# Conditioning products straight from the fp32 weights: no split, five raw pairs, fourteen split slots

## Chip, cores, metric

The kernel runs on the 8 cores of one Trainium2 chip. Each core computes its share of the tokens with the same weights. The metric is the device time of the slowest core in microseconds.

## The reference

One encoder layer is applied to a prompt of 2048 tokens and to 8 running streams of 16 tokens; D = 1024, D_FF = 2816, all fp32. Cut to what matters:

```python
mod = silu(c) @ w_ada + b_ada                  # c: one vector a request group; w_ada 1024 x 6144
sh1, sc1, gt1, sh2, sc2, gt2 = split(mod, 6)
h = rms_norm(x, g_pre_mix) * (1 + sc1) + sh1
q, k, v, glu_a, glu_b, gate_att, gate_conv = split(h @ w_in)
y_att = window_attention(q, k, v) @ w_o_attn
y_conv = silu(layer_norm(causal_dwconv(glu_a * sigmoid(glu_b), 31 taps))) @ w_pw
merged = sigmoid(gate_att) * y_att + sigmoid(gate_conv) * y_conv
x = x + gt1 * rms_norm(merged @ w_out, g_post_mix)
h2 = rms_norm(x, g_pre_ffn) * (1 + sc2) + sh2
f = (gelu(causal_dwconv(h2 @ w_gate, 3 taps)) * (h2 @ w_up)) @ w_down
x = x + gt2 * rms_norm(f, g_post_ffn)
```

## The kernel before

**Units.** All weights are cut into 160 units of 1024 x 128 (8 blocks of 128 x 128, 512 KB each) in one fixed order, STREAM. 48 of them belong to w_ada: ("ada", part, k) with part 0 to 5 for sh1, sc1, gt1, sh2, sc2, gt2 and k for the 128 features. The parts 0 and 1 come first, between the first input units; 2, 4 and 3 are strewn among the input, att, pw and out units (for instance unit 62 is ("ada", 4, 6), 67 and 69 are ("ada", 3, 0) and (3, 1), 71 is (3, 2), 74 and 76 are (3, 3) and (3, 4), 83 is (3, 7)); the 8 of part 5 are units 86 to 93. Then 22 gate and 22 up units and 22 down units follow.

**Path of a unit.** SyncE loads units in pairs (pair n holds units 2n and 2n + 1) into a ring of RAW_PAIRS buffers `raw`; before it loads pair n it waits until both units of pair n - RAW_PAIRS have been split. ScalarE writes the fp16 high part `w_hi` into a split slot (`high_parts`, line 806; seven high parts are cast by VectorE, line 1030), and GpSimd (line 509) or VectorE (line 1033) the bf16 rest `w_lo = raw - w_hi`. TensorE multiplies high x high, high x low and low x high: 24 matmuls for a whole tile of 128 output features (line 527). A conditioning unit takes 16 matmuls with 4 moving columns, fp16 (line 553), since the two conditioning vectors are kept as high and low parts, `cond4`.

**Order.** Every engine runs its own program in a fixed order with semaphores between them. ScalarE calls `high_parts(last)` at points of its program, with a lead of LEAD = 10 units ahead of the tile it reads next (12 at the pw tiles and in the MLP), and does nothing else until those units have landed and been cast. VectorE does the same with `vector_lows`. TensorE goes through: token sums, four groups of four conditioning units (EARLY = 4), each followed by what of the first six input tiles its features allow (`first_tiles`); input tiles with attention items behind them (`attention_behind`: scores at tile t, transposes two tiles later, output three later); the att tiles (`mix`); the convolution's mean (line 730), the last four input tiles, between them the token sums and the spread of the LayerNorm; the pw tiles; the out tiles; the units of part 5 with the post norm's token sums and spread (lines 569 and 580) between them; then the MLP and the down projection. `late_products(u)` does the conditioning units that follow unit u in STREAM. `coefficients` (VectorE) adds bias and gain once TensorE's count `ada_mm` is reached.

**VectorE in between.** 124 taps of the 31-tap convolution (lines 1209 and 1212) fill VectorE while tiles and attention go on; ScalarE does the softmax's exp and the copies, squares and tanh of the norms (line 929 and its neighbours), and casts `merged` (line 944) as soon as VectorE has added a tile.

## Time and profile before

| | |
|---|---|
| device time, median of 3 runs | 566.53 us (566.27 to 567.15) |
| profiled execution, span of the slowest core | 568.7 us (the eight cores 559.8 to 568.7) |
| TensorE, VectorE, ScalarE, GpSimd busy | 412.9, 451.3, 267.8, 263.0 us |
| matmul records; VectorE, GpSimd instructions | 3773; 738, 119 |
| loads of weights | 80 pairs of 1024 KB |

The busy times are those of the slowest core in the profiled execution; its own time is its span, and the device time that is measured without the profiler stands above it. An engine's idle time matters only where it is on the chain that ended last. The granted TensorE clock has two levels, 1.0 (2.4 GHz) and 0.5 (1.2 GHz).

### The profile page before, as it was taken

Reading aid. Unit: us, or ns where it says so; the run is one execution under the profiler, and the core shown is the slowest. Engines: PE = TensorE matmul, PEld = TensorE weight load, DVE = VectorE, ACT = ScalarE, POOL = GpSimd, SP = SyncE. Lnnn points to the kernel's source line nnn. Section 1 sums busy time; section 2 is a strip of 40 time slices with the busy share of each in tenths; the row PEclk is TensorE's granted clock in tenths of the full one; section 3 lists DMA queues with packets and bytes.
Section 4 is the critical chain, followed back from the end, with each engine's and each line's share of the span. In section 5 each row is a group of like instructions: output and inputs, shape, how many; then the busy total and the mean of one; then the engine's idle time right before and its main releaser. Section 6 shows DMA issues by size and latency. Waiting matters only on the chain.

```text
span 568.7 us, 9519 instructions; the slowest of 8 cores (559.8 to 568.7 us)
## 1 busy us (share of the span) xinstructions
PE 412.9 (73%) x3773; PEld 324.7 (57%) x3773; DVE 451.3 (79%) x738; ACT 267.8 (47%) x549; POOL 263.0 (46%) x119
## 2 busy tenths in 40 slices
PE   4256599407774992797974669988888899399893
PEld 4234386305562772585854457766666677288682
DVE  2799879999999899789897977888888878612404
ACT  3537267214462552683635544555555565713300
POOL 0346849905553482555447633555555544312101
PEclk9999799856897896798895678999999989599895
DMA  8876576435323035445487306544444435325202
GB/s 215 273 262 216 194 252 206 165 111 186 120 104 149 10 140 196 175 159 218 153 288 229 141 1 205 191 150 153 162 156 152 148 103 178 111 83 133 39 1 79
DMA packets 15197, 88.23 MB, mean 155 GB/s; under 512 B 3216, under 2 KB 4496, under 8 KB 4912
## 3 DMA queue, kind: packets, MB, share of 16 engines
q1 hardware_dynamic: 15008, 87.47, 45.0%
q8 instruction: 30, 0.49, 0.3%
q14 instruction: 15, 0.12, 0.1%
q10 hardware_dynamic: 144, 0.14, 0.1%
HBM read 86.14 MB, written 1.54 MB: 154 GB/s over the span
## 4 chain that ended last, share of the span: by engine, by line
DVE 64%; PE 14%; ACT 9%; DMA 7%; issue 5%; SPq 0%; DVEq 0%; ACTq 0%
DVE conv_words L1212 17%; PE banks L527 10%; DVE w_lo L1033 7%; DVE conv_words L1460 6%; DMA raw<-in_w 4%; ACT w_hi L806 4%; DVE conv_words L1462 4%; DVE acc L1379 3%; DMA xres<-in_x 3%; DVE shared L1442 2%; DVE h_words L1407 2%; DVE merged_words L1259 2%; DVE h_words L1177 2%; PE banks L580 2%; DVE merged_words L1353 1%
## 5 line engine op out<-in xcount | busy, mean ns | idle before, releaser
L509 POOL TENSOR_TENSOR w_lo<-raw,w_hi 128x1024 bf16<-128x1024 f32 x108 | 259.9, 2422 | 265.3 <-ACT w_hi L806 265.2
L527 PE MATMUL banks<-h_words,w_hi 128*128 128x276 f16 (+3 forms) x1184 | 233.0, 298 | 36.8 <-DVE up_shift L1472 15.6
L806 ACT ACTIVATE w_hi<-raw 128x1024 f16<-128x1024 f32 x153 | 155.5, 1046 | 57.1 <-DMA raw<-in_w 57.0
L527 PE MATMUL banks<-h_words,w_lo 128*128 128x276 f16 (+3 forms) x592 | 176.2, 298 | 0.0
L527 PEld LDWEIGHTS banks<-h_words,w_hi 128*128 128x128 f16 x1184 | 118.4, 103 | 77.1 <-issue 23.0
L1212 DVE SCALAR_TENSOR_TENSOR conv_words<-glu,cst,conv_words 128x304 f32<-128x304 f32 x120 | 105.1, 942 | 0.0
L527 PE MATMUL banks<-shared,w_hi 128*128 128x272 f16 x352 | 65.7, 291 | 12.7 <-DVE shared L1442 10.2
L1033 DVE TENSOR_TENSOR w_lo<-raw,w_hi 128x1024 bf16<-128x1024 f32 x52 | 68.5, 1330 | 7.2 <-ACT w_hi L806 6.9
L527 PEld LDWEIGHTS banks<-h_words,w_lo 128*128 128x128 bf16 x592 | 60.6, 102 | 17.3
L527 PE MATMUL banks<-shared,w_lo 128*128 128x272 f16 x176 | 51.2, 291 | 0.0
L1460 DVE TENSOR_SCALAR conv_words<-conv_words,cst 128x274 f32<-128x274 f32 x22 | 36.9, 1677 | 15.6 <-ACT conv_words L990 15.6
L527 PEld LDWEIGHTS banks<-shared,w_hi 128*128 128x128 f16 x352 | 35.6, 102 | 21.5 <-DVE shared L1442 11.0
L1379 DVE TENSOR_TENSOR acc<-acc,gated 128x274 f32<-128x274 f32 (+1 forms) x18 | 16.2, 899 | 37.1 <-ACT gated L1011 37.0
L998 ACT ACTIVATE conv_words<-conv_words 128x274 f32<-128x274 f32 x22 | 9.5, 431 | 60.6 <-DVE conv_words L1462 60.5
L553 PE MATMUL banks<-cond,w_hi 128*128 128x4 f16 x384 | 24.0, 166 | 11.5 <-DVE mod L1062 7.7
L553 PEld LDWEIGHTS banks<-cond,w_hi 128*128 128x128 f16 x384 | 23.1, 100 | 13.0 <-POOL w_lo L509 8.2
L671 PE MATMUL banks<-cst,merged_words 128*128 128x128 f32 x20 | 4.2, 345 | 34.4 <-DVE merged_words L1259 34.4
L527 PE MATMUL banks<-merged_words,w_hi 128*128 128x274 f16 x128 | 25.4, 300 | 4.0 <-DVE shared L1363 4.0
L553 PE MATMUL banks<-cond,w_lo 128*128 128x4 f16 x384 | 23.7, 165 | 0.0
L527 PE MATMUL banks<-att,w_hi 128*128 128x274 f16 x128 | 22.9, 280 | 1.0 <-DVE att L1272 1.0
L1462 DVE SCALAR_TENSOR_TENSOR conv_words<-conv_words,cst 128x274 f32<-128x274 f32 x44 | 22.2, 504 | 1.6
L671 PEld LDWEIGHTS banks<-cst,merged_words 128*128 128x128 f32 x20 | 2.7, 171 | 35.6 <-DVE merged_words L1259 35.6
(168 smaller groups left out, 548.5 us busy)
## 6 DMA issues: line engine op xcount, KB each, us to landing
raw<-in_w SPq DMA_DIRECT2D x80, 1024.0 KB, 6.4
xres<-in_x SPq DMA_DIRECT2D x2, 800.0 KB, 13.7
out_y<-xres SPq DMA_DIRECT2D x3, 272.0 KB, 2.2
cst<-in_consts SPq DMA_DIRECT2D x1, 485.0 KB, 4.9
out_y<-xres ACTq DMA_DIRECT2D x1, 136.0 KB, 2.0
out_y<-xres SPq DMA_DIRECT2D x1, 136.0 KB, 3.6
bias_s<-merged_words SPq DMA_DIRECT2D x8, 5.0 KB, 4.7
out_kp<-kk SPq DMA_DIRECT2D x1, 64.0 KB, 7.4
```

The lines of the kernel that those rows point to most:

```text
L509: nc.gpsimd.tensor_tensor(w_lo[:, SLOT[u]], raw_unit(u), w_hi[:, SLOT[u]], ALU.subtract)\
L527: ins = pe.matmul(out, a[:, SLOT[u], wk, :], moving[:, xpart, k0 + n, cols], start=start and n == part == 0, stop=stop and n == len(tiles) ...
L553: ins = pe.matmul(out, a[:, SLOT[u], kt, :], cond4[:, kt, :], start=kt == 0 and a is w_hi, stop=kt == KD - 1 and a is w_lo)
L580: ins = pe.matmul(psum[:, ROWS[kind], at[c]:at[c] + width], ones[0:width, :], diag[0:width, c, 0:width], start=True, stop=True)
L806: act.activation(w_hi[:, SLOT[u]], raw_unit(u), ACT.Copy).then_inc(hi_done, 1)
L1033: dve.tensor_tensor(w_lo[:, SLOT[u]], raw_unit(u), w_hi[:, SLOT[u]], ALU.subtract).then_inc(lo_vector, 1)
L1177: dve.scalar_tensor_tensor(out=h[:, 1, k, 0:S0], in0=hx[:, k, 0:S0], scalar=mod[:, 0, k, 0:1], in1=h[:, 0, k, 0:S0], op0=ALU.add, op1=ALU. ...
L1212: ins = dve.scalar_tensor_tensor(out=out, in0=src, scalar=tap, in1=out, op0=ALU.mult, op1=ALU.add)
L1259: dve.tensor_tensor(rows(keys, nr), rows(keys, nr), over_keys(total, keys), ALU.mult).then_inc(probs, 1)
L1379: ins = dve.tensor_tensor(total, sq[:, 0, 0:n] if k == 1 else total, sq[:, k, 0:n], ALU.add)
L1460: own.link(dve.tensor_scalar(gconv, src, tap, fconv_b[:, i:i + 1], ALU.mult, ALU.add))
L1462: ins = dve.scalar_tensor_tensor(out=gconv, in0=src, scalar=tap, in1=gconv, op0=ALU.mult, op1=ALU.add)
```

## The change

The 48 conditioning units are no longer split. TensorE multiplies the fp32 block in `raw` with the fp32 `cond_silu`, 8 matmuls with 2 moving columns a unit. The raw buffer of such a unit is released when TensorE has done its product (`ada_mm`) instead of when it has been split. The ring has five pairs instead of four, the split parts have 14 slots instead of 16. `coefficients` reads 2 columns a feature instead of 4 and does one add a part. In the opening TensorE takes the next group of conditioning units before the second half of a group's tile products, and the spread follows group 0; the conditioning units behind the first three out tiles now stand ahead of those tiles.

```diff
--- before.py
+++ after.py
@@ -102,14 +102,19 @@
 DONE_ORDER += [u for u in range(UNITS) if u not in DONE_ORDER]
 USED = {u: n + 1 for n, u in enumerate(DONE_ORDER)}
 
-RAW_PAIRS = 4
-SLOTS = 16
+RAW_PAIRS = 5
+SLOTS = 14
+
+
+def split(u):
+
+    return STREAM[u][0] != "ada"
 
 
 def split_slots():
 
     held, slot, before = [None] * SLOTS, {}, {}
-    for u in range(UNITS):
+    for u in filter(split, range(UNITS)):
         s = min(range(SLOTS), key=lambda n: -1 if held[n] is None else USED[held[n]])
         slot[u], before[u], held[s] = s, held[s], u
     return slot, before
@@ -121,11 +126,6 @@
 def low_by_vector(u):
 
     kind, *n = STREAM[u]
-    if kind == "ada":
-        part, k = n
-        if part < 2:
-            return part == 1 or k in (0, 4)
-        return k % (4 if part == 2 else 2) == 1
     if kind == "in":
         return n[0] == 3
     return kind in ("pw", "out", "up", "down") and n[0] % 2 == 1 and (kind, n[0]) != ("up", 1)
@@ -137,11 +137,11 @@
 
 
 def highs_by_act(u):
-    return sum(not whole_by_vector(v) for v in range(u + 1))
+    return sum(split(v) and not whole_by_vector(v) for v in range(u + 1))
 
 
 def lows(u, by_vector):
-    return sum(low_by_vector(v) == by_vector for v in range(u + 1))
+    return sum(split(v) and low_by_vector(v) == by_vector for v in range(u + 1))
 
 
 
@@ -194,7 +194,7 @@
 NORMS = {"pre": (0, XC, XC // 4), "var": (1, DC, DC // 4), "post": (2, MC, 69), "ffn": (3, MC, 69),
          "end": (4, FC, FC // 4)}
 
-ADA_COL = {0: 0, 1: 32, 2: 64, 4: 96, 3: 128, 5: 160}
+ADA_COL = {0: 0, 1: 16, 2: 32, 4: 48, 3: 64, 5: 80}
 TOKEN_COL = 504
 
 
@@ -301,8 +301,6 @@
         coefs_done = sb("coefs_done", [P, 1])
         cond_tanh = sb("cond_tanh", [P, KD, 2])
         cond_silu = sb("cond_silu", [P, KD, 2])
-        cond4 = sb("cond4", [P, KD, 4], F16)
-        ada_sum = sb("ada_sum", [P, 3, KD, 2])
         mod = sb("mod", [P, 6, KD, 2])
         ln_b_half = sb("ln_b_half", [P, CT])
 
@@ -411,9 +409,7 @@
         def wait_used(eng, u):
 
             kind, n = STREAM[u][0], STREAM[u][-1]
-            if kind == "ada":
-                eng.wait_ge(ada_mm, sum(name[0] == "ada" for name in STREAM[:u + 1]))
-            elif kind in ("att", "pw"):
+            if kind in ("att", "pw"):
                 eng.wait_ge(mm, TILE["mix_att" if kind == "att" else "mix_conv", 2 * n + 1] + 1)
             elif kind == "down":
                 ends = [(KD * v + KD - 1) % FT == FT - 1 for v in range(n + 1)]
@@ -424,10 +420,14 @@
             else:
                 eng.wait_ge(mm, TILE[STREAM[u]] + 1)
 
-        def wait_raw_and_slot(eng, u):
+        def wait_raw(eng, u):
 
             n = u // 2
             eng.wait_ge(w_in[n % RAW_PAIRS], 16 * (n // RAW_PAIRS + 1))
+
+        def wait_raw_and_slot(eng, u):
+
+            wait_raw(eng, u)
             if SLOT_BEFORE[u] is not None:
                 wait_used(eng, SLOT_BEFORE[u])
 
@@ -443,7 +443,7 @@
 
         def ada_columns(part, k0, k1):
             at = ADA_COL[part]
-            return psum[:, ADA_EARLY if part < 2 else ADA_LATE, at + 4 * k0:at + 4 * k1]
+            return psum[:, ADA_EARLY if part < 2 else ADA_LATE, at + 2 * k0:at + 2 * k1]
 
         def raw_unit(u):
             return raw[:, u // 2 % RAW_PAIRS, u % 2]
@@ -464,7 +464,10 @@
                 if n >= RAW_PAIRS:
 
                     for u in (2 * (n - RAW_PAIRS), 2 * (n - RAW_PAIRS) + 1):
-                        wait_low(sp, u)
+                        if split(u):
+                            wait_low(sp, u)
+                        else:
+                            sp.wait_ge(ada_mm, sum(not split(v) for v in range(u + 1)))
                 sp.dma_start(raw[:, n % RAW_PAIRS].rearrange("p u k c -> p (u k c)"), w[n, :, :])\
                   .then_inc(w_in[n % RAW_PAIRS], 16)
                 if n == 0:
@@ -503,7 +506,7 @@
             nc.gpsimd.tensor_copy(glu[:, :, GP:GP + TAPS - 1], const("conv_hist")).then_inc(staged, 1)
 
             for u in range(UNITS):
-                if not low_by_vector(u):
+                if split(u) and not low_by_vector(u):
 
                     pool.wait_ge(hi_done, highs_by_act(u))
                     nc.gpsimd.tensor_tensor(w_lo[:, SLOT[u]], raw_unit(u), w_hi[:, SLOT[u]], ALU.subtract)\
@@ -541,7 +544,7 @@
             def ada_product(u):
 
                 _, part, k = STREAM[u]
-                wait_low(pe, u)
+                wait_raw(pe, u)
                 if part == 0 and k % 2 == 0 and k > 0:
 
                     pe.wait_ge(mod_ready, k // 2)
@@ -549,9 +552,7 @@
                     pe.wait_ge(mod_ready, EARLY + part - 3)
                 out = ada_columns(part, k, k + 1)
                 for kt in range(KD):
-                    for a in (w_hi, w_lo):
-                        ins = pe.matmul(out, a[:, SLOT[u], kt, :], cond4[:, kt, :],
-                                        start=kt == 0 and a is w_hi, stop=kt == KD - 1 and a is w_lo)
+                    ins = pe.matmul(out, raw_unit(u)[:, kt, :], cond_silu[:, kt, :], start=kt == 0, stop=kt == KD - 1)
                 ins.then_inc(ada_mm, 1)
 
             def late_products(u):
@@ -618,18 +619,23 @@
 
 
 
-            for g in range(EARLY):
+            def early_products(g):
                 for k in (2 * g, 2 * g + 1):
                     for part in (0, 1):
                         ada_product(UNIT["ada", part, k])
-                if g == 0:
-                    spread("pre")
-                else:
+
+            early_products(0)
+            spread("pre")
+            for g in range(EARLY):
+                if g > 0:
                     if g == EARLY - 1:
 
                         pe.wait_ge(bias_read, 1)
                     pe.wait_ge(h_ready, 2 * g)
                     first_tiles(range(2 * g - 2, min(2 * g, OUTER)), 0, 2 * g)
+                if g < EARLY - 1:
+                    early_products(g + 1)
+                if g > 0:
                     pe.wait_ge(h_ready, 2 * g + 2)
                     first_tiles(range(min(2 * g, OUTER)), 2 * g, 2 * g + 2)
 
@@ -755,9 +761,9 @@
                         if k == KD - 1:
                             ins.then_inc(mm, 1)
 
-            tiles_by_features([("out", m) for m in range(3)], merged, MC, mg_lo, 0)
             for m in range(3):
                 late_products(UNIT["out", m])
+            tiles_by_features([("out", m) for m in range(3)], merged, MC, mg_lo, 0)
             for m in range(3, KD):
                 whole_tile(TILE["out", m], UNIT["out", m], merged, slice(0, MC)).then_inc(mm, 1)
                 late_products(UNIT["out", m])
@@ -801,7 +807,7 @@
 
                 while highs[0] <= min(last, UNITS - 1):
                     u = highs[0]
-                    if not whole_by_vector(u):
+                    if split(u) and not whole_by_vector(u):
                         wait_raw_and_slot(act, u)
                         act.activation(w_hi[:, SLOT[u]], raw_unit(u), ACT.Copy).then_inc(hi_done, 1)
                     highs[0] += 1
@@ -1037,7 +1043,7 @@
             def vector_lows(last):
 
                 while lowed[0] <= min(last, UNITS - 1):
-                    if low_by_vector(lowed[0]):
+                    if split(lowed[0]) and low_by_vector(lowed[0]):
                         low(lowed[0])
                     lowed[0] += 1
 
@@ -1050,17 +1056,11 @@
             def coefficients(parts, k0, k1, count, ready=None):
 
                 dve.wait_ge(ada_mm, count)
-                products = []
                 for n, part in enumerate(parts):
-                    p4 = ada_columns(part, k0, k1).rearrange("p (k n) -> p k n", n=4)
-                    products.append(p4)
-                    own.mark(dve.tensor_tensor(ada_sum[:, n, k0:k1, :], p4[:, :, 2:4],
-                                               const("b_ada")[:, part, k0:k1].unsqueeze(2)
-                                               .broadcast_to([P, k1 - k0, 2]), ALU.add))
-                own.wait()
-                for n, part in enumerate(parts):
-                    ins = dve.tensor_tensor(mod[:, part, k0:k1, :], products[n][:, :, 0:2],
-                                            ada_sum[:, n, k0:k1, :], ALU.add)
+                    ins = dve.tensor_tensor(mod[:, part, k0:k1, :],
+                                            ada_columns(part, k0, k1).rearrange("p (k n) -> p k n", n=2),
+                                            const("b_ada")[:, part, k0:k1].unsqueeze(2)
+                                            .broadcast_to([P, k1 - k0, 2]), ALU.add)
                     if n < len(parts) - 1:
                         own.mark(ins)
                 mods[0] += 1
@@ -1116,9 +1116,7 @@
             dve.wait_ge(tanh_ready, 1)
             own.link(dve.scalar_tensor_tensor(out=cond_silu[:, :, :], in0=cond_tanh[:, :, :], scalar=1.0,
                                               in1=const("cond"), op0=ALU.add, op1=ALU.mult))
-            own.link(dve.tensor_scalar(cond4[:, :, 0:2], cond_silu[:, :, :], 0.5, None, ALU.mult))
-            dve.scalar_tensor_tensor(out=cond4[:, :, 2:4], in0=cond_silu[:, :, :], scalar=0.5, in1=cond4[:, :, 0:2],
-                                     op0=ALU.mult, op1=ALU.subtract).then_inc(cond_ready, 1)
+            dve.tensor_scalar(cond_silu[:, :, :], cond_silu[:, :, :], 0.5, None, ALU.mult).then_inc(cond_ready, 1)
 
             own.mark(dve.tensor_scalar(sinks_neg[:, 0:4], const("sinks"), -1.0, None, ALU.mult))
             own.mark(dve.tensor_scalar(sinks_neg[:, 4:5], const("sinks_s"), -1.0, None, ALU.mult))
```

## Rows read from the trace of the kernel before

**Rows 1.** The page: span, and its busy time of each engine.

```profile
span 568.7 us, 9519 instructions; the slowest of 8 cores (559.8 to 568.7 us)
...
PE 412.9 (73%) x3773; PEld 324.7 (57%) x3773; DVE 451.3 (79%) x738; ACT 267.8 (47%) x549; POOL 263.0 (46%) x119
```

**Rows 2.** The page: chain that ended last, shares by engine.

```profile
DVE 64%; PE 14%; ACT 9%; DMA 7%; issue 5%; SPq 0%; DVEq 0%; ACTq 0%
```

**Rows 3.** Source views of the split lines: duration ns min/median/max; idle time until.

```profile
L806 ACT ACTIVATE w_hi<-raw x153: 1038/1041/1117, 10.3 to 529.2; 128x1024 f16<-128x1024 f32 x153
...
  DMA raw<-in_w: 57.0, 14
...
L1033 DVE TENSOR_TENSOR w_lo<-raw,w_hi x52: 1209/1218/3147, 11.4 to 539.8; 128x1024 bf16<-128x1024 f32 x52
...
L509 POOL TENSOR_TENSOR w_lo<-raw,w_hi x108: 2115/2326/6589, 21.3 to 529.4; 128x1024 bf16<-128x1024 f32 x108
```

**Rows 4.** Timelines of VectorE and GpSimd, 83 to 128 us: start, us.

```profile
83.63 36.92 DVE L1212 SCALAR_TENSOR_TENSOR conv_words<-glu,cst,conv_words 128x304 f32<-128x304 f32 x28
120.47 1.21 DVE L1033 TENSOR_TENSOR w_lo<-raw,w_hi 128x1024 bf16<-128x1024 f32 x1
121.61 2.75 DVE L1212 SCALAR_TENSOR_TENSOR conv_words<-glu,cst,conv_words 128x304 f32<-128x304 f32 x6
...
84.36 30.06 POOL L509 TENSOR_TENSOR w_lo<-raw,w_hi 128x1024 bf16<-128x1024 f32 x13 [3.91 <-ACT w_hi L806]
```

**Rows 5.** Timeline of TensorE, 139.5 to 143 us: a tile, a conditioning unit.

```profile
139.55 0.41 PE L527 MATMUL banks<-h_words,w_hi 128*128 128x274 f16 x2
...
142.37 0.17 PE L553 MATMUL banks<-cond,w_hi 128*128 128x4 f16 x1
...
142.42 0.16 PE L553 MATMUL banks<-cond,w_hi 128*128 128x4 f16 x1
```

**Rows 6.** Timelines of TensorE: fp32 records of lines 597, 569 and 580, and tiles.

```profile
5.70 7.04 PE L597 MATMUL banks<-cst 128*64 128x32 f32 x128 [5.70 <-DMA cst<-in_consts]
...
21.62 1.50 PE L569 MATMUL banks<-ones,acc 128*100 128x1 f32 x8 [8.88 <-DVE acc L1151]
...
44.39 0.46 PE L527 MATMUL banks<-h_words,w_lo 128*128 128x304 f16 x1
...
56.04 0.29 PE L527 MATMUL banks<-h_words,w_lo 128*128 128x304 f16 x1
...
237.84 0.71 PE L569 MATMUL banks<-ones,acc 128*76 128x1 f32 x8 [2.10 <-DVE acc L1320]
...
243.43 0.94 PE L580 MATMUL banks<-diag,ones 76*128 76x76 f32 x7
...
307.40 1.48 PE L580 MATMUL banks<-diag,ones 69*128 69x69 f32 x6
```

**Rows 7.** Windows: busy of PE, PEld, DVE, ACT, POOL, granted clock, DMA.

```profile
131.00:184.00 53.00, 37.57 (x324) 27.65 (x324) 51.90 (x82) 23.82 (x63) 27.22 (x13) 0.85 0.38 136
302.00:321.00 19.00, 11.20 (x165) 9.41 (x166) 15.26 (x29) 10.29 (x21) 12.60 (x6) 0.50 0.65 216
```

**Rows 8.** Source view of the load of raw.

```profile
DMA to landing us min/median/max: 4.8/6.4/21.5
```

**Rows 9.** Timeline of ScalarE, 216 to 312 us.

```profile
245.26 0.54 ACT L929 ACTIVATE conv_words<-conv_words,cst 128x304 f32<-128x304 f32 x1
...
257.19 0.43 ACT L944 ACTIVATE merged_words<-gated 128x274 f16<-128x274 f32 x1 [1.37 <-DVE gated L1368]
```

**Rows 10.** Chains, 226:262 and 300:312 us; one wait of TensorE.

```profile
238.54 4.49 PE banks L527 x24
...
304.21 1.11 PE banks L569 x8
...
306.90 1.99 PE banks L580 x8
...
PE banks L527 <- DVE w_lo L1033: 2.4, 1, 2.4
```

## The prediction

> **What bounds the kernel now.** First the page: VectorE is busy 451.3 us of 568.7, TensorE 412.9, GpSimd 263.0 [rows 1], and the chain that ended last is 64% VectorE and 14% TensorE [rows 2]. VectorE is the bound, but not evenly. Next the helpers' own lines: the change takes 48 of 160 units out of the split, and the lines give 1.04 us for a high part on ScalarE, 1.22 us for a low part on VectorE when nothing disturbs it, 2.33 us for one on GpSimd [rows 3]. Then the timeline of the first taps of the causal convolution: while GpSimd makes 13 low parts in 30.06 us, VectorE gets through 28 taps in 36.92 us; without GpSimd 6 taps take 2.75 us, 0.45 us each [rows 4]. (36.92 - 28 x 0.45) / 13 = 1.9 us: a GpSimd low part costs VectorE 1.9 us while it taps. The profiled execution spans 568.7 us against a median of 566.5 us for the runs (0.4% more); I make the sum against 568.7 and add the difference to 566.5. About 0.2% of the time can be told from no change.
>
> **What the fp32 product costs.** Today a conditioning unit is 16 fp16 matmuls that start 0.025 us apart [rows 5]: 0.4 us. After, it is 8 fp32 matmuls with 128 weight columns and 2 moving ones. The trace has none with 2 moving columns, but its fp32 matmuls appear as two records each, and the nearest are the ones of line 580, also with 128 weight columns. At 1.2 GHz six such records take 1.48 us with a last one of 0.42 us: (1.48 - 0.42) / 5 = 0.21 us each; at the full clock seven take 0.94 us with a last one of 0.275: 0.11 us each [rows 6]. Line 569, with one moving column, shows that the moving side sets nothing: 100 weight columns cost (1.50 - 0.31) / 7 = 0.17 us [rows 6], in proportion to 128 columns 0.22. So a unit costs 16 x 0.213 = 3.4 us at the low clock or 16 x 0.112 = 1.8 us at the high one, against 0.4. That is 67 us more TensorE work for 48 units at best, 144 us at worst.
>
> Which clock? The opening run of 128 fp32 records at line 597 is 7.04 us without a gap [rows 6], and line 569 is still at 0.17 us per 100 columns 9 us later, where the same line at 237.84 pays 0.07 us for 76 columns. The first 55 us have no clock record (the digits say 1.0); durations tell. In 302 to 321 us, where TensorE ran mostly small matmuls, the granted clock was 0.50 [rows 7]. Tile matmuls last 0.46 us at 44 us and 0.29 at 56 us [rows 6], so there the clock rose for a while after a burst of tile work. I take 1.2 GHz where conditioning products stand alone, 2.4 GHz where they stand between whole tiles. The Trainium skill ("TensorE: Matmul & The Clock Gate", LDWEIGHTS and Fast Weight Load) says that a weight load lasts its columns over 1.2 GHz and that the fast load is for types other than FP32. By 128 / 1.2 = 107 ns for each of 16 records a unit would be 1.7 us everywhere, an estimate; rows 6 show twice that at the low clock. By that figure the time would come out near the 549 us of rival 2.
>
> **The opening (to 83 us).** Today 16 units wait for splits. After, TensorE starts them at 22.98 as soon as the token sums are out, four a group: 13.6 us a group at 3.4. Group 0 ends at 36.6, the spread (2.0) at 38.6, group 1 at 52.3, 12 tile matmuls at 0.25 (3.0) 55.3, group 2 at 69.0, 12 + 24 more (9) 78, group 3 at 91.7, and the remaining 96 tile matmuls 11.3 us (0.118 us each, a whole tile of 24 being 142.37 - 139.55 = 2.8 us [rows 5]) plus 1.5 for the slow start: 104.5. Now the first tap starts at 83.63 [rows 4], about 1.2 us after the last of them. That is +22. The tile bursts will raise the clock for part of groups 2 and 3, as it was at 56 us [rows 6]; I take off 5. **+17**, bounds -12 (1.8 us a unit throughout, and the raw pairs still arrive) and +22. VectorE's low parts and ScalarE's highs that go away here are hidden behind TensorE, so they give nothing.
>
> **Convolution and attention (to 229 us).** Before the first softmax VectorE has 36 taps. Today they meet 13 low parts of GpSimd; after, the conditioning ones go and the pairs behind them come later, so I count 7: 36 x 0.45 + 7 x 1.9 = 29.5 us against 40.7. With the VectorE low part of 1.2 us at 120.47 gone too: **-12**. In the attention items GpSimd loses 4 low parts and VectorE one; TensorE gains 6 units x 1.4 = 8.4 us, which it has idle time for, since it is busy 37.57 of 53 us [rows 7]. Four of VectorE's 1.9 and one 1.2 would be 8.8 us; TensorE and the loads will take a part back: **-6.5**, bounds -10 and 0. In the rest, VectorE would save two low parts of its own and two of GpSimd's, 6.2 us, but three products (5.4 us) and two late pairs stand ahead of ScalarE's squares: **+1**, bounds -6 and +5.
>
> **The raw ring, the hidden part of the change.** A conditioning unit now keeps its raw buffer until TensorE has used it, where a split freed it some 10 units earlier. The ring is 5 pairs, so 10 units; ScalarE runs high_parts 10 to 12 units ahead, in program order, before its next vital work. A load takes 4.8 us at least, 6.4 in the median [rows 8]. Where the freeing product comes late, ScalarE stands still.
> - Before the LayerNorm's tanh (line 929, now at 245.26 [rows 9]), ScalarE must make the highs of units 72 and 73. Their pair 36 takes the buffer of pair 31, which holds conditioning unit 62; TensorE does that only after input tile 27. 238.54 + 4.49 = 243.0 (now [rows 10]) - 0.5 (shift so far) + 2 (clock) + 1.8, + 5.2 load, + 2.0 highs = about 253, and yc comes some 6.6 us late.
> - Before the first merge high (257.19 now [rows 9]) it must make the high of unit 78: pair 39 takes pair 34's buffer, which holds unit 69, done after merge tile 3. From the start of these tiles: 4 x 1.5 + 2 x 1.8 = 9.6, + 5.5 load, + highs 1.5: 16.6 us instead of about 6. Then units 80 (behind unit 71) and 84 (behind unit 74). Against that, VectorE loses a low part and three GpSimd collisions. The last merge high comes another 6 us late. Together **+12.6**; bounds 0 (loads in time) and +18.
>
> **Output tiles and the post norm (277 to 309 us).** Tiles 3 to 7 of out are 5 x 2.9 and three products 5.4 us, so TensorE is the bound: 20 us against 18 now, in which VectorE casts and subtracts. ScalarE waits for pair 47 behind unit 83 before it reads out 6, which puts the coefficients back 3 us. Then the serial block: units (5, 0) and (5, 1), token sums, three units, spread. Now the token sums start at 304.21 and the spread ends at 308.90 [rows 10]; after, five units at about 3.0 us (between 1.8 and 3.4) stand in that chain instead of 2 us of fp16 ones mostly under VectorE's root. In sum **+9.5**, bounds +3 and +12. The remaining three units lie under VectorE's residual and norm work (309 to 335 us), ScalarE's highs 100 to 106 wait for their pairs but meet fewer collisions: 0, bounds -3 and +4.
>
> **The MLP and the down projection.** Nothing in them is removed; 14 slots hold more than the lead of 12 and ask for no new wait. At the end 5 raw pairs instead of 4 start the last loads earlier, which removes TensorE's wait of 2.4 us for a low part [rows 10]: **-2.4**. The coefficients with one add less: under 0.3 us each, 7 times, partly hidden: -0.5.
>
> Sum: 17 - 12 - 6.5 + 1 + 12.6 + 9.5 + 0 - 2.4 - 0.5 = **+18.7**. 566.5 + 18.7 = 585 us.
>
> **Rivals.**
> 1. Slower, as summed: 585 us, 573 to 597 from the middle of the bounds. Chance 0.50.
> 2. The stream of fp32 products lifts the clock. Place: the opening and the post norm; price: 1.8 instead of 3.4 us. The opening is then -12 instead of +17 and the post norm 7 us cheaper: +18.7 - 29 - 7 = -17, 549 us, faster. It decides below some 2.6 us a unit (half-way). Against it are the 7 us at line 597. For it: TensorE has no gap then. The Trainium skill's same page (Part 1: The HAM clock gate) says that activity releases the throttle; by that rule an unbroken product stream would be the fast case. Chance 0.13.
> 3. The ring hides its loads (ScalarE's waits don't come, since the pairs arrive as now): +18.7 - 12.6 = +6, 573 us. Today ScalarE waits 57.0 us for raw in all [rows 3], so there is little reserve. Chance 0.15.
> 4. The convolution stage gives nothing back, since TensorE and the ring pace it instead of VectorE: half to all of the 12 + 6.5 us is missing, +28 to +37, 594 to 603 us. Chance 0.12.
> 5. VectorE relief wins everywhere: 24 low parts x 1.2 plus 24 x 1.9 us is up to 74 us; only the 8 or so collisions on the chain that TensorE leaves free count, and the opening is at its mid price: 555 to 565 us. Chance 0.05.
> 6. All cancels within 0.2%: 0.03. The remaining 0.02 is over 603 us.
>
> **Numbers.** Range 564 to 603 us: it leaves out rival 2 and part of 5 below, the 0.02 above. Alone, my forecast is 573 to 597. Faster by over 0.2%: 0.13 + 0.04 = 0.17; within: 0.03; slower: 0.80.
>
> **What would show it.** Right: records of the new product 0.21 us apart before 60 us; first tap near 100 us; GpSimd 84 and VectorE 28 low parts; first taps in about 30 us; ScalarE waiting for raw over 90 us in all, with a stall before lines 929 and 944; the spread of the post norm ending near 330 us; no hole of TensorE in the down stage. Wrong: 0.11 us steps in the opening (rival 2), ScalarE's wait for raw at 57 us or under (rival 3), no gain between the first softmax and the last tap (rival 4).

## The result

The changed kernel takes 621.9 us (median of 5 runs, 618.6 to 623.0) against 566.5 us (566.1 to 568.9) of the kernel before in the same session: ratio 1.097, 95% interval 1.094 to 1.100. It is slower by 55.3 us where +18.7 us was forecast, above the range.

The first view is the list of cores of the profiled execution of the changed kernel.

```profile
core 0: 603.3 us, clock 0.892
core 1: 596.7 us, clock 0.888
core 2: 604.2 us, clock 0.898
core 3: 596.9 us, clock 0.887
core 4: 616.8 us, clock 0.848
core 5: 612.8 us, clock 0.854
core 6: 604.2 us, clock 0.890
core 7: 597.7 us, clock 0.886
```

Two cores stand apart, 4 and 5. In each of the five runs there were one or more pairs like this one. Windows of core 4 and of core 1 (length; busy of PE, PEld, DVE, ACT, POOL; granted clock, DMA share) show why. First core 4:

```profile
90.00:94.00 4.00, 4.00 (x30) 3.01 (x28) 0.00 (x0) 0.22 (x1) 0.00 (x0) 0.81 0.94 309
...
90.00:252.00 162.00, 152.61 (x957) 114.49 (x955) 91.66 (x202) 50.39 (x128) 75.19 (x26) 0.72 0.36 125
252.00:616.00 364.00, 303.92 (x2330) 250.43 (x2328) 220.16 (x425) 155.93 (x349) 117.88 (x52) 0.88 0.39 137
```

and core 1:

```profile
90.00:94.00 4.00, 4.00 (x35) 3.19 (x33) 2.94 (x11) 1.78 (x8) 0.00 (x0) 1.00 0.00 0
...
90.00:252.00 162.00, 132.60 (x1016) 104.82 (x1014) 101.47 (x225) 58.16 (x142) 77.61 (x27) 0.90 0.35 125
252.00:596.00 344.00, 291.81 (x2245) 240.98 (x2242) 210.14 (x403) 148.20 (x335) 115.27 (x51) 0.88 0.39 139
```

In 90 to 94 us core 4 was granted a third level, 0.81, where core 1 had 1.00. The level comes back until 252 us, so that the mean clock up to there is 0.72 against 0.90; afterwards the two are alike, at 0.88. So there are two questions: what the change costs a core without that level, and what the level adds. A core's mean clock tells its group (here 0.886 and more against 0.855 and less), and I give the medians of both. For the changed kernel they are 600.6 us without the level (22 cores) and 615.7 with it (18); for the kernel before, over the 53 runs beside the experiments, 561.3 us (206 cores) and 562.7 (218). The change itself is thus +39.3 us, and the level, which cost the kernel before 1.4 us in the median (six of its pairs stood at 570 to 573 us), now costs 15.

### The profile page after: what moved, and what is told of

It is laid out like the page before. It is cut to its first block, busy times and chain, and to the rows that moved or that the text cites. A ratio compares the mean times of both kernels' runs of the same rounds, so it can differ in the third digit from the quotient of the medians.

```text
span 616.8 us, 9364 instructions; the slowest of 8 cores (596.7 to 616.8 us)
## 1 busy us (share of the span) xinstructions
PE 533.7 (87%) x3773; PEld 436.7 (71%) x3773; DVE 338.0 (55%) x696; ACT 227.3 (37%) x506; POOL 211.5 (34%) x95
## 3 DMA queue, kind: packets, MB, share of 16 engines
q1 hardware_dynamic: 15008, 87.47, 40.8%
## 4 chain that ended last, share of the span: by engine, by line
PE 54%; DVE 19%; DMA 11%; ACT 9%; issue 3%; POOL 3%; SPq 0%; DVEq 0%; ACTq 0%
PE banks L530 32%; PE banks L555 18%; DMA raw<-in_w 9%; DVE conv_words L1458 6%; ACT w_hi L812 3%; DVE conv_words L1460 3%; POOL w_lo L512 3%; DVE w_lo L1039 2%; DMA xres<-in_x 2%; DVE shared L1440 2%; PE banks L581 1%; ACT conv_words L994 1%; PE banks L570 1%; DVE conv_words L1478 1%; DVE conv_words L1449 1%
## 5 line engine op out<-in xcount | busy, mean ns | idle before, releaser
L512 POOL TENSOR_TENSOR w_lo<-raw,w_hi 128x1024 bf16<-128x1024 f32 x84 | 208.4, 2492 | 360.3 <-ACT w_hi L812 360.3
L530 PE MATMUL banks<-h_words,w_hi 128*128 128x276 f16 (+3 forms) x1184 | 249.5, 312 | 20.6 <-DVE up_shift L1470 16.6
L530 PE MATMUL banks<-h_words,w_lo 128*128 128x276 f16 (+3 forms) x592 | 184.6, 312 | 0.0
L812 ACT ACTIVATE w_hi<-raw 128x1024 f16<-128x1024 f32 x110 | 113.4, 1047 | 143.9 <-DMA raw<-in_w 143.8
L555 PEld LDWEIGHTS banks<-cond_silu,raw 128*128 128x128 f32 x768 | 129.7, 266 | 8.3 <-issue 7.4
L555 PE MATMUL banks<-cond_silu,raw 128*128 128x2 f32 x768 | 128.3, 301 | 7.1 <-DVE mod L1060 7.1
L530 PE MATMUL banks<-shared,w_hi 128*128 128x272 f16 x352 | 62.9, 284 | 10.2 <-DVE shared L1440 10.2
L1210 DVE SCALAR_TENSOR_TENSOR conv_words<-glu,cst,conv_words 128x304 f32<-128x304 f32 x120 | 62.6, 593 | 0.0
L1377 DVE TENSOR_TENSOR acc<-acc,gated 128x274 f32<-128x274 f32 (+1 forms) x18 | 12.6, 699 | 49.5 <-ACT gated L1017 30.3
L1039 DVE TENSOR_TENSOR w_lo<-raw,w_hi 128x1024 bf16<-128x1024 f32 x28 | 35.8, 1288 | 0.1
L1060 DVE TENSOR_TENSOR mod<-banks,cst 128x4 f32<-128x4 f32 (+1 forms) x12 | 1.5, 159 | 42.8 <-PE banks L555 42.8
L1440 DVE TENSOR_TENSOR shared<-conv_words,shared 128x272 f16<-128x272 f32 x22 | 20.8, 944 | 0.8 <-ACT shared L1007 0.6
L530 PE MATMUL banks<-att,w_lo 128*128 128x274 f16 x64 | 20.8, 325 | 0.0
```

Source lines behind the costliest of these rows:

```text
L512: nc.gpsimd.tensor_tensor(w_lo[:, SLOT[u]], raw_unit(u), w_hi[:, SLOT[u]], ALU.subtract)\
L530: ins = pe.matmul(out, a[:, SLOT[u], wk, :], moving[:, xpart, k0 + n, cols], start=start and n == part == 0, stop=stop and n == len(tiles) ...
L555: ins = pe.matmul(out, raw_unit(u)[:, kt, :], cond_silu[:, kt, :], start=kt == 0, stop=kt == KD - 1)
L812: act.activation(w_hi[:, SLOT[u]], raw_unit(u), ACT.Copy).then_inc(hi_done, 1)
L1039: dve.tensor_tensor(w_lo[:, SLOT[u]], raw_unit(u), w_hi[:, SLOT[u]], ALU.subtract).then_inc(lo_vector, 1)
L1210: ins = dve.scalar_tensor_tensor(out=out, in0=src, scalar=tap, in1=out, op0=ALU.mult, op1=ALU.add)
```

## The profile after

The page, of core 4, beside [rows 1, 2]: busy times, then the chain that ended last by engine and by line.

```profile
PE 533.7 (87%) x3773; PEld 436.7 (71%) x3773; DVE 338.0 (55%) x696; ACT 227.3 (37%) x506; POOL 211.5 (34%) x95
...
PE 54%; DVE 19%; DMA 11%; ACT 9%; issue 3%; POOL 3%; SPq 0%; DVEq 0%; ACTq 0%
PE banks L530 32%; PE banks L555 18%; DMA raw<-in_w 9%; DVE conv_words L1458 6%; ACT w_hi L812 3%; DVE conv_words L1460 3%; POOL w_lo L512 3%; DVE w_lo L1039 2%; DMA xres<-in_x 2%; DVE shared L1440 2%; PE banks L581 1%; ACT conv_words L994 1%; PE banks L570 1%; DVE conv_words L1478 1%; DVE conv_words L1449 1%
```

VectorE went from 64% of the chain to 19%, TensorE from 14% to 54%, a third of it the new products (L555). The source views of the split lines, of core 4, answer [rows 3]; behind them stand the waits of SyncE's queue:

```profile
L812 ACT ACTIVATE w_hi<-raw x110: 1038/1041/1087, 39.2 to 571.7; 128x1024 f16<-128x1024 f32 x110
...
  DMA raw<-in_w: 143.8, 28
...
L1039 DVE TENSOR_TENSOR w_lo<-raw,w_hi x28: 1211/1220/3160, 69.0 to 589.1; 128x1024 bf16<-128x1024 f32 x28
...
L512 POOL TENSOR_TENSOR w_lo<-raw,w_hi x84: 2114/2130/15126, 40.3 to 571.9; 128x1024 bf16<-128x1024 f32 x84
```

and the queue's waits (releaser; us in all, times, longest):

```profile
SPq L470 <- PE banks L555: 230.4, 25, 23.6
SPq L405 <- DVE w_lo L1039: 166.0, 17, 21.3
SPq L471 <- PE banks L555: 97.9, 10, 19.7
```

ScalarE now waits 143.8 us for raw (116.9 to 127.0 on the six cores without the level, 51.3 to 63.8 on the eight cores before). SyncE shows who holds the buffers: it waits 328 us for conditioning products before it may load.

The stages, as medians over the cores of a profiled execution (start times in us, each read off the core's timeline). The last column is an experiment below.

| | before | changed, no third level | changed, cores 4 and 5 | changed, LEAD = 7 |
|---|---|---|---|---|
| first tap | 80.2 | 94.2 (+14.0) | 96.5 | 94.1 |
| first softmax (L1242) | 121.5 | 123.7 (+2.2) | 126.2 | 123.5 |
| last softmax | 174.8 | 175.1 (+0.3) | 182.8 | 171.1 |
| first att tile | 202.1 | 212.9 (+10.8) | 224.5 | 199.4 |
| first merge cast (L950) | 254.7 | 281.1 (+26.4) | 295.6 | 244.6 |
| post norm's spread ends | 306.6 | 347.2 (+40.6) | 361.4 | 304.4 |
| down stage begins | 472.4 | 513.2 (+40.8) | 527.5 | 470.2 |
| end | 562.0 | 600.5 (+38.5) | 614.8 | 555.8 |

Where is the loss? The chain of core 1 (start, us, what) between the last softmax and the first att tiles:

```profile
191.45 1.69 PE banks L555 x16
193.20 4.82 DMA raw<-in_w
198.07 0.94 issue
200.10 4.58 PE banks L530 x24
204.68 1.69 PE banks L555 x16
206.39 4.69 DMA raw<-in_w
...
212.07 1.04 ACT w_hi L812
```

Read it as a loop: a product ends, only then may SyncE load the next pair into its buffer, the load takes 4.7 us, ScalarE stands in `high_parts` until it lands and reads TensorE's finished tile only then, TensorE goes on and comes to the next product. The other large piece of the loss lies behind the last out tile. The timeline of core 1:

```profile
324.49 6.96 PE L555 MATMUL banks<-cond_silu,raw 128*128 128x2 f32 x32 [7.18 <-DVE mod L1060]
331.31 1.07 PE L570 MATMUL banks<-ones,acc 128*69 128x1 f32 x8
332.24 10.38 PE L555 MATMUL banks<-cond_silu,raw 128*128 128x2 f32 x48
342.48 1.95 PE L581 MATMUL banks<-diag,ones 69*128 69x69 f32 x8
```

TensorE stands 7.2 us before (5, 0), 6.6 to 8.2 on the six cores. This hole isn't new. The kernel before has it too, 7.7 to 10.2 us on its eight cores; on core 1:

```profile
302.18 0.16 PE L553 MATMUL banks<-cond,w_hi 128*128 128x4 f16 x1 [7.67 <-DVE mod L1062]
```

New is the time of the products behind it: from (5, 0) to the end of the spread it takes 20 us, where the kernel before took 6.7 on this core (5.5 to 7.0 on all). Of that, token sums to spread end went from the 4.7 us of [rows 10] to 13.1.

## The experiments

All are timed against the kernel before on the same chip. "Without" and "with" are medians over the cores without and with the third level, over all runs of a kernel. Where no ratio stands, none was worked out for want of runs; those of before_plus_products and fp32_parts_2_3_4 rest on two runs each.

| kernel | median us | ratio (95%) | without | with |
|---|---|---|---|---|
| before | 566.5 | | 561.3 | 562.7 |
| changed | 621.9 | 1.097 (1.094 to 1.100) | 600.6 | 615.7 |
| ring_5_14 | 565.1 | 0.998 (0.996 to 1.001) | 562.1 | 573.0 |
| cheap_product | 550.7 | 0.972 (0.966 to 0.979) | 534.9 | 547.7 |
| before_plus_products | 626.9 | 1.104 (1.100 to 1.108) | 616.8, all | |
| fp32_parts_0_1 | 585.3 | | 576.9 | 589.7 |
| fp32_part_5 | 566.8 | 1.000 (0.998 to 1.003) | 561.8 | 568.6 |
| fp32_parts_2_3_4 | 594.1 | 1.048 (1.043 to 1.053) | 573.0 | 587.0 |
| fp32_without_part_5 | 609.6 | | 589.5 | 602.2 |
| old_opening_order | 621.8 | | 600.5 | 615.4 |
| spread_early | 624.0 | 1.096 (1.088 to 1.104) | 603.1 | 616.5 |
| no_load_wait_at_out_6 | 612.0 | 1.076 (1.069 to 1.084) | 591.5 | 603.6 |
| lead_7 | 588.8 | | 557.5 | 578.0 |
| lead_7_from_att_on | 593.8 | 1.045 (1.040 to 1.051) | 571.2 | 586.1 |
| before_lead_7 | 635.1 | 1.119 (1.115 to 1.124) | 622.2 | 628.1 |
| cheap_product_lead_7 | 518.0 | 0.912 (0.908 to 0.916) | 505.9 | 513.1 |
| four_pairs_lead_7 | 664.5 | | 641.3 | 656.9 |
| fp32_parts_2_5 | 574.7 | 1.013 (1.006 to 1.020) | 563.0 | 570.2 |
| fp32_2_5_lead_7 | 564.4 | 0.992 (0.988 to 0.996) | 543.4 (2 cores) | 557.4 |
| fp32_2_to_5_lead_7 | 568.5 | | 544.0 | 561.9 |

### One side at a time

**ring_5_14.**

```diff
 (before)
-RAW_PAIRS = 4
-SLOTS = 16
+RAW_PAIRS = 5
+SLOTS = 14
```

> The kernel before with nothing changed but the ring: five raw pairs, fourteen split slots. If the ring's own size is harmless, as the prediction had it (-2.4 us for the down tail), this takes 564 to 567 us, and no core shows a granted clock between 0.5 and 1.0. If the fourteen slots are what makes ScalarE stand, it takes over 571 us, since all 160 units still need a slot here and so press on the slots harder than in the changed kernel.

The ring's size alone is no change that can be measured (562.1 against 561.3 us on the cores without the level). The expectation had no core at the level; six of the 80 had it, and they stood at 573 us. So the level can cost 11 us in a kernel that has none of the new products.

**cheap_product.**

```diff
-ins = pe.matmul(out, raw_unit(u)[:, kt, :], cond_silu[:, kt, :], ...)
+ins = pe.matmul(out, raw_unit(u)[:, kt, :].bitcast(BF16)[:, 1::2], cond16[:, kt, :], ...)
```

> The changed kernel in all its order, ring and releases, but TensorE multiplies only the upper 16 bits of each weight of a conditioning unit (read as bf16 in place in the raw buffer) with a bf16 conditioning vector: 8 records of one pass a unit instead of 16. It leaves out the lower bits of those weights. If the cost of the change is TensorE's fp32 time, then what is left is the relief of VectorE, GpSimd and ScalarE, and the time is under the one before, 545 to 562 us, without a granted clock of 0.81 on any core. If the cost is that the raw buffers are released by TensorE and so late (the prediction's ring, +12.6 us), it stays at 575 us or more.

534.9 us without the level: 26 us under the kernel before, 66 under the changed one. The relief is real, and with cheap products the kernel would win. By stages, most of the 66 us comes at two places: the first tap is at 61.7 us, 32 us earlier than in the changed kernel, and from the first merge cast to the end of the spread it takes 45 us instead of 66. Between them, from the last softmax to the first merge cast, it still takes 97.2 us, against 106.5 in the changed kernel and 80.1 in the kernel before (each core's own difference, medians of the cores without the level). So in that stretch most of the loss stays when the products are cheap. The third level appeared here too, so it isn't the fp32 products of these units that call it.

**before_plus_products.**

```diff
 (before, behind the split product)
+spare = psum[:, ADA_EARLY if part < 2 else ADA_LATE, 480:482]
+for kt in range(KD):
+    ins = pe.matmul(spare, cst[:, 16 * kt:16 * kt + P], cst[:, 0:2], start=kt == 0, stop=kt == KD - 1)
```

> The kernel before with its split, ring and order untouched, but after each conditioning unit TensorE also does the same eight fp32 matmuls (128 weight columns, 2 moving) on resident constants, into columns that nothing reads. So TensorE gets the change's work with none of its relief and with no raw buffer held. If TensorE's time is what costs, then as in the changed kernel the first tap comes some 14 us late and the undisturbed cores are at 585 us or more, against 561 of before and 600 of the changed kernel; what is missing to the 600 is the ring's holding of buffers. If the held raw buffers are the main cost, it stays under 580 us on undisturbed cores.

The kernel before with the work added and nothing taken away is at 616.8 us (median of all its cores; its mean clocks don't part into groups), where all cores of the changed one have a median of 604.4. The first tap came at 113.8 us, +34 and not +14: there each product also stands behind its split, so this run doesn't price the opening of the changed kernel. It does bear on the stretch from the last softmax to the first merge cast: 83.0 us, against 80.1 before and 106.5 changed. The same work on TensorE costs 3 us there when no raw buffer waits for it.

### Which parts

```diff
+FP32 = (0, 1)      # then (5,); (2, 3, 4); (0, 1, 2, 3, 4)
-    return STREAM[u][0] != "ada"
+    return STREAM[u][0] != "ada" or STREAM[u][1] not in FP32
```

> The changed kernel with only the sixteen units of the opening (parts 0 and 1) as fp32 products; the 32 later conditioning units are split as before. Theory A, stages add up: first tap near 97 to 100 us on every core, +14 us, of which the tap stage gives back some 7: 572 to 580 us. Theory B, the lower clock of 0.81 on some cores comes from a TensorE that has fallen behind and then works without holes: the level shows here too, since the tiles behind a late opening come without idle time, and the time is 585 us or more.

> The changed kernel with only the eight units of part 5 as fp32 products, the other 40 split as before. By the prediction the block between the last out tile and the end of the post norm's spread costs up to 9.5 us more, so 570 to 576 us, with the opening as before. If all eight units lie on the chain at 3.4 us (27 us at the granted clock of 0.5, of which 2 or 3 were there before), it is 585 us or more. No core should show a granted clock of 0.81.

> The changed kernel with only the 24 units strewn among input, att, pw and out tiles (parts 2, 3, 4) as fp32 products; the opening's and part 5's are split. Parts 0 and 1 alone gave 15.6 us more on the undisturbed cores (576.9 against 561.3), part 5 alone 0.5. If the parts simply add, these must bring the rest of the 39 us, some 23 us: 584 us on undisturbed cores. If the parts cost what they do only together (each late product late because the others are), it is under 575 us.

> The changed kernel with the eight units of part 5 split as before. Part 5 alone cost nothing, since its first products began 3 us after the last tile of out and stood under VectorE's own work. Theory A, it costs nothing here either: undisturbed cores stay at 600 us. Theory B, behind late loads the eight units of 3.4 us stand on the chain (token sums to the end of the spread took 13.1 us there against 4.7 before): undisturbed cores at 585 to 592 us.

On the cores without the level: +15.6 for the opening, +0.5 for part 5, +11.7 for parts 2 to 4, +28.2 for parts 0 to 4 (the sum would be 27.3), +39.3 for all. The opening and the middle add. Part 5 costs nothing alone and 11.1 us behind the others. The timeline of fp32_part_5, core 0, shows its cover:

```profile
288.16 4.35 PE L570 MATMUL banks<-cond_silu,raw 128*128 128x2 f32 x32
292.37 1.07 PE L585 MATMUL banks<-ones,acc 128*69 128x1 f32 x8
```

Its first two products start right behind the last tile and the spread ends at 308.4 us in the median, against 306.6 before: VectorE has no low parts of part 5 to make, and its sums are ready sooner. TensorE's hole before (5, 0), 7.7 to 10.2 us before, is 0 to 1.1 us here. That pays for the longer products. The expectation for the time, 570 to 576 us, was missed, and so was that of no core at the level: twelve of the 88 had it here, and six of the 32 in fp32_parts_0_1.

### The order

**old_opening_order**, with the loop of before in the opening.

```diff
-                if g < EARLY - 1:
-                    early_products(g + 1)
+                early_products(g) (ahead of all of the group's tiles)
```

> The changed kernel with the opening in the order of before (a group of four conditioning units, then all tile products that its features allow). With the new order a group's products fill TensorE's wait for the features' coefficients. The first tap should come 0 to 6 us later than in the changed kernel if TensorE then waits for the coefficients after each group; if tile products between the groups hold the clock up for the next group, it comes earlier, by up to 10 us. No other stage should change.

600.5 against 600.6 us without the level; the first tap of the profiled execution, median of all eight cores, is at 95.9 against 95.6 us. The new order is worth nothing.

**spread_early.**

```diff
                 if k == 2:
                     token_sums("post")
-                elif k == 5:
                     spread("post")
```

> The changed kernel with the post norm's spread directly behind its token sums, before units (5, 2) to (5, 4) instead of after them. The three products lay 10.4 us in the chain between the two; VectorE's root needs only some 2.5 us. Theory A, the chain goes through the spread: undisturbed cores gain 6 to 8 us on the changed kernel's 600.6. Theory B, what follows is held by ScalarE's high parts up to unit 99, whose pair takes the buffer of (5, 0) and (5, 1) and the next, so the residual stage starts as late as before: gain under 2 us.

Theory B was the case. The spread of core 3 ended at 338.3 us instead of some 344, but the chain then ran through the six products behind it and a load of 5.2 us at 358.8 before ScalarE went on. Nothing was gained: 603.1 us on six cores without the level, against 600.6.

**no_load_wait_at_out_6.**

```diff
-                    high_parts(UNIT["out", max(m, 2)] + LEAD)
+                    high_parts(UNIT["out", max(m, 2)] + LEAD - 2 * (m == 6))
...
-            high_parts(UNIT["out", KD - 1] + LEAD)
+            high_parts(UNIT["out", KD - 1] + LEAD - 2)
```

> The changed kernel with ScalarE's lead two units shorter at out tile 6 and behind tile 7 (high parts up to unit 93 instead of 94 and 95), so that it reads out tiles 6 and 7 without waiting for pair 47, which SyncE can only load behind unit 83. TensorE stood 7.2 us before (5, 0) for that. If this wait is on the chain, 4 to 7 us less on undisturbed cores (600.6 in the changed kernel). If the loads that come later then hold the residual stage instead, under 2 us.

9.1 us less, more than either theory gave it. That is two units of lead at one place, and TensorE's hole before (5, 0) is gone on all eight cores. In the changed kernel VectorE had no low parts of part 5 to make, which alone closed the hole in fp32_part_5; ScalarE's wait for the load behind unit 83 kept it open. So part 5's extra price of 11.1 us is for the most part a relief that this wait kept from coming.

### The lead

**lead_7.**

```diff
-LEAD = 10
+LEAD = 7
```

> The changed kernel with LEAD = 7 instead of 10 for ScalarE and VectorE: high and low parts are made three units less ahead, up to the last out tile. The prediction put 12.6 us of the cost on ScalarE standing before vital work until late pairs land. If that is so, a shorter lead gives back 6 us or more of it, undisturbed cores at 594 or less. If the stalls are hidden, or the shorter lead only makes TensorE wait for low parts instead, no change or slower.

43 us less without the level: 557.5, under the 561.3 of the kernel before. The whole, with the level on most of its cores, is 588.8 us and still slower than the 566.8 of the kernel before in that session. The waits of ScalarE for raw, stretch 80 to 215 us, on core 3 before, core 1 changed and core 3 with lead 7:

```profile
ACT w_hi L806 <- DMA raw<-in_w: 8.1, 4, 2.5
```

```profile
ACT w_hi L812 <- DMA raw<-in_w: 53.6, 12, 9.2
```

```profile
ACT w_hi L812 <- DMA raw<-in_w: 6.8, 5, 1.8
```

Over the whole span it is 117 to 127 us in the changed kernel and 39 to 46 with lead 7. The two kernels are alike until the first softmax (123.7 and 123.5 us) and part where the loop of load and product begins.

**lead_7_from_att_on**, **before_lead_7**, **cheap_product_lead_7**. The first has the edit at its place only, the others are the kernels of the names with the edit of lead_7.

```diff
+LATER_LEAD = 7
-                high_parts(UNIT["att", m // 2] + LEAD)
+                high_parts(UNIT["att", m // 2] + LATER_LEAD)
... (and so at each later call up to the last out tile, in both engines)
```

> The changed kernel with the lead of 7 only from the att tiles to the last out tile; over the input tiles, and for VectorE in the MLP, it stays 10. Milestones on a quiet core: with LEAD = 7 everywhere, high part of pw 0 at 217 instead of 229 us, of gate 0 at 292 instead of 321. So of the gain 12 us should come from the input stage and up to 30 from the later one: this kernel at 570 to 580 us on undisturbed cores if the stages act one by one, and 558 if the input stage's share is lost later anyway.

> The kernel before with LEAD = 7 instead of 10, as a control: the same edit took undisturbed cores of the changed kernel from 600.6 to about 558 us. If ScalarE's standing before late pairs is a cost that the change made (a raw buffer is held until TensorE has used it), the kernel before, whose buffers are freed by the split, gains nothing: 558 to 567 us. If the lead was too long already, it gains 10 us or more too.

> The kernel with the products on the upper 16 bits only (it leaves out the lower bits of the conditioning weights) and LEAD = 7. It takes away both suspects, TensorE's time and ScalarE's lead. If the two costs are one and the same (a raw buffer is late because the product before it took long), the shorter lead brings nothing here: 535 us on undisturbed cores as with 10. If holding the buffers costs by itself, it gains 5 us or more.

From the att tiles on, the shorter lead gives 29.4 of the 43.1 us. With lead 7 everywhere the first att tile came 13.5 us earlier, which is the rest, so the stages add. The kernel before with lead 7 was 61 us slower, which neither theory had. The stages say where: up to the post norm's spread it is level with the kernel before (304.9 us on cores 2 and 3 against 306.6), where the changed kernel gained 42.8; it loses all of it in the MLP and the down stage (end +59), in which LEAD also sets how far ahead VectorE makes its low parts. From 350 us on ScalarE waited 97.0 us for raw (core 2) against 18.4 in the kernel before (core 3), and 96.1 in four_pairs_lead_7 (core 0) against 8.8 with lead 7 and five pairs (core 3): the MLP loses where lead 7 meets four pairs. So the control answers the question for the stages in dispute: the stall is the change's own. The chain of the MLP's loss was not followed further.

With the cheap product the shorter lead still gives 29 us, so holding the buffers costs by itself; long products make it 43. The stretch from the last softmax to the first merge cast shows it best: 106.5 us changed, 97.2 with the cheap product, 73.2 with lead 7, 75.0 with both, 80.1 before.

**four_pairs_lead_7**, the changed kernel with `RAW_PAIRS = 4`, `SLOTS = 16`, `LEAD = 7`:

```diff
-RAW_PAIRS = 5
-SLOTS = 14
-LEAD = 10
+RAW_PAIRS = 4
+SLOTS = 16
+LEAD = 7
```

> The changed kernel (all 48 units fp32) with LEAD = 7 and the ring of before, four raw pairs and sixteen slots. Five pairs with that lead had undisturbed cores at about 558 us. A lead of 7 in a ring of 8 units stands to it about as 10 in a ring of 10: if the price of the lead is the raw buffers that products hold, one pair less brings back a good part of the 42 us, 575 us or more on undisturbed cores. If the lead costs in some other way, the ring's size is worth under 5 us, as it was for the kernel before (565.1 against 567.6 us).

Slower by 84 us, but most of it is the MLP's again. At the post norm's spread cores 0 and 1 stand at 318.9 us against 304.4 with five pairs: 14.5 us for one pair less, where the kernel before was 1.9 us faster there with four than with five. Room in the ring and lead trade against each other, as the loop says.

### Towards a faster version

```diff
+FP32 = (2, 5)      # the third kernel: (2, 3, 4, 5)
-LEAD = 10          # the second and the third
+LEAD = 7
```

> The changed kernel with parts 2 and 5 as fp32 products, the rest split. Part 5 alone cost 0.5 us on undisturbed cores, parts 2, 3 and 4 together 11.7 us. Part 2 stands among the input tiles with taps and attention, where TensorE has holes and VectorE is the bound, so it may be the part that pays: 555 to 562 us on undisturbed cores if so, and the kernel is then not slower than before. If each of the three parts costs its third, 566 us.

> Parts 2 and 5 as fp32 products with LEAD = 7; the version that the runs so far point to. It has 16 fp32 units and keeps the opening of before in price. fp32 parts 2 and 5 with a lead of 10 were at 563 us on undisturbed cores, 574.7 in all. If the lead gives back what the held buffers of part 2 cost, 550 to 560 us on undisturbed cores and 560 to 566 in all, under the kernel before; if not, 574 as before.

> Parts 2 to 5 as fp32 products with LEAD = 7, the opening's parts 0 and 1 split. The opening as fp32 cost 15.6 us on undisturbed cores at a lead of 10. If that price is TensorE's time in the opening and nothing else, undisturbed cores come to 558 - 16 = 542 us, and the whole to 560 to 565 us with the lower granted clock on some cores. If the split opening needs the longer lead as the kernel before does (635 us with 7), it is over 570 us.

`FP32 = (2, 5)` with a lead of 10 is at 563.0 us without the level, between its two expectations. With `LEAD = 7` it is 0.8% faster than the kernel before, a small gain but clear of its interval: 564.4 us against 567.7 in its session. `FP32 = (2, 3, 4, 5)` has good cores, 544.0 us without the level (542 was expected), but six of its eight profiled cores had it, and with it they stand at 561.9; the whole, 568.5 us, missed the expected 560 to 565.

## Why the prediction was wrong

By its own steps, on cores without the third level (forecast, then measured in the table of stages).

- **Price of a product: as forecast.** The timeline of core 0 shows the first three groups, 13.6 us each in the forecast:

```profile
20.00 13.79 PE L555 MATMUL banks<-cond_silu,raw 128*128 128x2 f32 x64
...
35.46 13.70 PE L555 MATMUL banks<-cond_silu,raw 128*128 128x2 f32 x64
...
52.01 13.65 PE L555 MATMUL banks<-cond_silu,raw 128*128 128x2 f32 x64
```

The fourth, right behind tiles, took 9.4 us: two units of 1.9 us, then the price rose back to 3.5. A unit between warm tiles took 1.84 us (1.8). So products keep the clock that they find for a while and don't lift it, and rival 2 was not the case.
- **Opening: +17, measured +14.0.** cheap_product's first tap at 61.7 us shows what stands behind it: with cheap products the opening would have been 18.5 us faster than before. The fp32 products took 32 us more than the cheap ones there.
- **To the first softmax: -12, measured -11.8.** The size is right by luck. I had VectorE's taps disturbed by seven GpSimd low parts, and I took off the low part at 120.47 twice, since the 40.7 us already held it (the sum gives 11.2). In the trace the first 34 taps weren't disturbed at all; VectorE then stood 13.7 us for the scores (last section).
- **Attention items: -6.5, measured -1.9.** Here rival 4 was the case in part.
- **Rest of the convolution and the ring: +1 and +12.6, measured +10.5 to the first att tile and +15.6 from there to the first merge cast, +26.1 in all. This is the step that failed.** The ring's mechanism was right, and "where the freeing product comes late, ScalarE stands still" is what the chain shows. But I worked it out at two places only, before the tanh and before the merge, and took the stretch from the last softmax to the att tiles by VectorE's rows, since VectorE was the bound there. It was relieved of being so: its last tap came 5.0 us earlier than before while the att tile came 10.8 us later. From the last softmax to the first merge cast the kernel before took 80.1 us, the changed one 106.5, and the changed one with lead 7 only 73.2; with the same work on TensorE and no buffers held it was 83.0 (before_plus_products). Over the whole kernel the wait of the lead is 43.1 us (lead_7), against the 12.6 and the 3 that I gave it.
- **Output tiles and post norm: +9.5, measured +14.2.** The product block was sized too small: from (5, 0) to the end of the spread +13.2 us, five units at the low clock on the chain. The 3 us for pair 47 had the wrong base: the hole of TensorE there was 8.0 us before and is 7.1 now. What the wait for pair 47 cost is that the hole didn't close, and 9.1 us were to be had by taking it away.
- **MLP and end: -2.9, measured -2.1.** The hole of TensorE in the down stage is gone.

The forecast's relief was sound where the ring let it through: with lead 7 the first att tile is 16.6 us better off than the first tap, against the 17.5 forecast up to there. Rival 4 (the convolution stage gives nothing back, "TensorE and the ring pace it instead of VectorE", 594 to 603 us; I gave it 0.12) has the time of the cores without the level, 600.6 us, but only part of the mechanism. Up to the last softmax 13.7 of its 18.5 us were given back, and its sign, no gain between the first softmax and the last tap, didn't show: that took 97 us against 104. That TensorE and the ring set the pace holds for the stretch after it. Rival 3 is refuted by the 143.8 us of waits.

- **Not foreseen: the third clock level.** The prediction took two levels, as the trace of the kernel before has them. The third adds 15 us to a core, and the metric takes the slowest of eight. Slowest over undisturbed core: 566.5 - 561.3 = 5.2 us before, 621.9 - 600.6 = 21.3 us after. That difference of 16 us is most likely the level's share of the 36.6 us that the forecast missed; the rest is in the terms above.

## What to carry to other kernels

When a buffer's release moves from an early consumer to a late one, every engine that works ahead through that buffer has its lead to pay for: subtract the held units from the ring and walk the whole stream, not only the stages that look busy. Shorten the lead in the same edit, or the gain can't be seen (600.6 us with 10, 557.5 with 7, on cores without the level). And an engine that was idle a quarter of the time (TensorE 73% busy before, 87% on core 4 after) may have had a reserve against a lower clock, which work moved onto it uses up. The medians agree, 1.4 us for the level before and 15 after, but the 11 us in ring_5_14 don't, so this stays a suspicion.

## What the runs showed of the hardware

**A third clock level.** The records show 0.8125 (0.81 in the windows), on both cores of a pair at the same time to within 0.3 us, first seen between 54 and 183 us of a span, on one to four pairs. It came in kernels with and without the new products, and by the mean clocks in the kernel before as well, where it cost 1.4 us in the median; in the other kernels it was 6 to 21 us. How often it comes differs by chip or session: of the same kernel before, 17% and 21% of the cores had it in the sessions on two chips, 75% to 90% on three others. What calls it on one pair and not on another stays open. The Trainium skill ("TensorE: Matmul & The Clock Gate", Part 1: The HAM clock gate) describes a peak-current limit to 13/16 of the clock for a whole die once three of its cores run dense matmuls. The level agrees, 13/16 being 0.8125; here it took pairs of cores, with the other pair of the same die at the full clock.

**GpSimd can be the one that waits.** In [rows 4] VectorE's taps took 36.92 us for 28 while GpSimd made 13 low parts. After, the timelines of VectorE and of GpSimd on core 1 show

```profile
93.72 15.24 DVE L1210 SCALAR_TENSOR_TENSOR conv_words<-glu,cst,conv_words 128x304 f32<-128x304 f32 x34
```

```profile
95.58 17.45 POOL L512 TENSOR_TENSOR w_lo<-raw,w_hi 128x1024 bf16<-128x1024 f32 x2 [10.19 <-ACT w_hi L812]
```

34 taps at 0.45 us each, undisturbed, and one GpSimd low part stretched from 2.1 to 15.4 us under them; TensorE's next tiles waited 4.4 us for it, and VectorE then 13.7 us for the scores. In both cases the taps had begun first (83.63 against 84.36 us, 93.72 against 95.58), so that alone doesn't decide which of the two gives way. What does was not tried, and spans on GpSimd are rough.
